# Gate matrices of the dense tokens by indirect adding transfers instead of one-hot products, and low halves of U tiles on VectorE

**Profiler page.** The page is one execution under the profiler, slowest core; times in us unless marked ns, Lnnn a source line. Parts: engine busy times, 40 slices in busy tenths (PEclk is TensorE's granted clock), DMA queues, the critical chain, the costliest instruction groups (busy, mean ns, idle before and its releaser), DMA issues.

```text
span 1719.3 us, 34685 instructions
## 1 busy us (share of the span) xinstructions
PE 1668.3 (97%) x13743; PEld 1527.0 (89%) x13743; DVE 1221.2 (71%) x3350; ACT 665.9 (39%) x1220; POOL 809.6 (47%) x683
## 2 busy tenths in 40 slices
PE   5999999999999999999999999999999999999996
PEld 2985688899999999999999999988888888888886
DVE  8989843199994899899898960266666666666654
ACT  2323443333333444444444444343333333333334
POOL 1200022345546344444434444567777777777730
PEclk8999999999999999999999999999999999999998
DMA  8555554578888799999999886789999999999971
GB/s 307 140 151 196 135 128 139 181 192 243 242 238 242 228 266 265 262 271 268 271 267 275 256 276 214 250 308 392 389 389 363 367 373 355 372 380 367 371 277 62
DMA packets 307714, 458.56 MB, mean 267 GB/s; under 512 B 27009, under 2 KB 217649, under 8 KB 305505
## 3 DMA queue, kind: packets, MB, share of 16 engines
q1 hardware_dynamic: 273648, 355.86, 65.4%
q0 software_dynamic: 33904, 100.48, 16.4%
HBM read 396.27 MB, written 127.10 MB: 304 GB/s over the span
## 4 chain that ended last, share of the span: by engine, by line
PE 89%; DVE 4%; ACT 2%; POOL 2%; DMA 1%; issue 1%; ACTq 0%; DVEq 0%; POOLq 0%
PE ps L2041 42%; PE ps L2075 25%; PE ps L1728 8%; PE ps L2014 5%; PE ps L2029 2%; POOL gathered_act L663 1%; PE ps L1660 1%; PE ps L1927 1%; DMA v_rows_ring<-v_rows,v_row_index 1%; PE ps L1982 1%; PE ps L1818 1%; DMA act_spill<-actr 0%; POOL v_rows_ring L672 0%; PE ps L1869 0%; PE ps L1898 0%
## 5 line engine op out<-in xcount | busy, mean ns | idle before, releaser
L2041 PE MATMUL ps<-h,hl 128*128 128x256 f32 (+1 forms) x6144 | 749.3, 283 | 0.0
L2041 PEld LDWEIGHTS ps<-h,hl 128*128 128x128 f32 x6144 | 740.9, 188 | 0.1
L884 ACT ACTIVATE hl<-raw 128x512 fp32r<-128x512 f32 x512 | 321.9, 630 | 661.0 <-PE ps L2041 444.3
L655 POOL TENSOR_TENSOR hl<-raw,hl 128x512 fp32r<-128x512 f32 x260 | 363.1, 1398 | 431.1 <-ACT hl L884 430.8
L2075 PEld LDWEIGHTS ps<-WH,hl 128*128 128x128 f32 x3072 | 473.6, 188 | 40.3 <-issue 38.6
L2075 PE MATMUL ps<-WH,hl 128*128 128x336 f32 x3072 | 488.0, 318 | 1.3 <-ACT actr L917 1.3
L1592 DVE TENSOR_TENSOR hl<-raw,hl 128x512 fp32r<-128x512 f32 x252 | 175.8, 698 | 207.8 <-ACT hl L884 206.7
L663 POOL DMA_INDIRECT gathered_act<-act_spill,act_index x184 | 215.3, 1170 | 62.9 <-issue 56.0
L1521 DVE TENSOR_SCALAR ohB<-iota_half,selT,gate_pieces 128x128 f16<-128x128 f16 x672 | 231.0, 384 | 0.0
L672 POOL DMA_INDIRECT v_rows_ring<-v_rows,v_row_index x184 | 178.3, 969 | 85.2 <-issue 48.9
L1519 DVE TENSOR_SCALAR ohA<-iota_half,selT 128x128 f16<-128x128 f16 x336 | 134.5, 400 | 24.0 <-PE ps L2029 22.0
(11 more groups left out here) (309 smaller groups left out, 1273.8 us busy)
## 6 DMA issues: line engine op xcount, KB each, us to landing
raw<-in_u SPq DMA_DIRECT2D x128, 512.0 KB
v_rows<-in_v SPq DMA_DIRECT2D x128, 512.0 KB, 5.8
raw<-in_v SPq DMA_DIRECT2D x128, 512.0 KB
act_spill<-actr SPq DMA_DIRECT2D x128, 260.0 KB, 3.2
raw<-in_w_ada SPq DMA_DIRECT2D x64, 512.0 KB
gate_spill<-stage SPq DMA_DIRECT2D x21, 1024.0 KB, 7.9
hring<-act_spill SPq DMA_DIRECT2D x128, 168.0 KB
gbp<-gate_spill SPq DMA_DIRECT2D x16, 1344.0 KB, 8.3
```

Of the source, the lines that this page charges most:

```text
L655: pool.tensor_tensor(hl[:, n % 2, 1, c], raw[:, n % NRAW, c], hl[:, n % 2, 0, c].bitcast(F32), ALU.subtract).then_inc(s_wlo, 1)
L884: act.activation(hl[:, n % 2, 0, c], raw[:, n % NRAW, c], ACT.Copy).then_inc(s_whi, 1)
L2041: last = pe.matmul(ps[:, 2 * (m % 2) + h, 0:b - a], hl[:, m % 2, w, q * P:(q + 1) * P], h2[:, r, q, a:b], start=q == 0 and (w, r) == (0, 0 ...
```

**Timings so far.**

| | before |
|---|---|
| time, median of 3 runs | 1722.38 us (1720.83 to 1723.45) |
| span of the profiled execution | 1719.3 us |
| TensorE matmuls busy | 1668.3 us (97%) |
| VectorE busy | 1221.2 us (71%) |
| ScalarE busy | 665.9 us (39%) |
| GpSimd busy | 809.6 us (47%) |
| HBM traffic | read 396.27 MB, written 127.10 MB |

**Task.**

```python
idx = jnp.take_along_axis(cand_i, pos, axis=-1)      # i1 * 128 + i2
g = jax.nn.softmax(top_s, axis=-1)                   # over the 16 of a head
ub = jnp.take(u_tab, ib, axis=0)
vb = jnp.take(v_tab, ib, axis=0)
act = jax.nn.gelu(jnp.einsum('tkd,td->tk', ub, xb))
out = jnp.einsum('tk,tkd->td', gb * act, vb)
```

**Patch.** The gate matrices are no longer made of one-hots. A DRAM tensor `gates` (expert row, expert column, token; 22 MB) is filled with zeros by 16 transfers, issued on the sync queue behind the loads of 16 of the 28 dense weight tiles of the earlier part. VectorE computes for each token and selected expert the place of its gate, and GpSimd issues one indirect transfer with `compute_op=add` for each of 3 token tiles x 128 selections, one 4-byte element per partition; it waits after every 16 (one head) until they have landed. The softmax and its exponentials are now made tile by tile. GpSimd makes the low halves of the first 13 U tiles only; VectorE makes all others, laid between the parts of the selection. The gates are loaded in another layout, the selection of the gathered tokens is transposed after step 83 instead of 118, and the wait behind step 120 is on the adding transfers.

```diff
-        gpd = nc.dram_tensor("gate_spill", [NB, P, NGS, JB * GBLK], F32, kind="Internal").ap()
+        gpd = nc.dram_tensor("gates", [P, NK, ND], F32, kind="Internal").ap()
+EXP_AT = {13: 0, 29: 1, 44: 2, 59: 3, 75: 4}
+LOW_POOL = 13
-GCH = 119
+GCH = 84
 PRE = 120
+ZCH = 8
+ZFIRST = 8
...
                 load(n)
+                if n in SPLIT and ZFIRST <= SPLIT.index(n) < ZFIRST + NK // ZCH:
+                    if SPLIT.index(n) == ZFIRST:
+                        sp.wait_ge(s_zs, 1)
+                    z = ZCH * (SPLIT.index(n) - ZFIRST)
+                    sp.dma_start(gpd[:, z:z + ZCH, :].rearrange("p n (h t) -> p (n h) t", h=2),
+                                 rstd[:, 0:ND // 2].rearrange("p (o t) -> p o t", o=1).broadcast_to([P, 2 * ZCH, ND // 2]))\
+                        .then_inc(s_zero, 16)
...
             def load_gates(b):
-                sp.dma_start(GBP[b % 2][:, :, :, :].rearrange("p k j t -> p (k j t)"),
-                             gpd[b].rearrange("p k n -> p (k n)")).then_inc(s_gl[b % 2], 16)
+                sp.dma_start(GBP[b % 2][:, :, :].rearrange("p j t -> p (j t)"),
+                             gpd[:, b * JB:(b + 1) * JB, :].rearrange("p j t -> p (j t)")).then_inc(s_gl[b % 2], 16)
...
             for m in range(NK):
-                sp.wait_ge(s_wlo, 2 * (m + 1))
+                lows_ready(sp, m, 2)
                 peer_tile(m + NRAW)
...
-                while GBLK * (stored + 1) <= tokens_before(m):
-                    sp.wait_ge(s_gev, SELC + GPB * (stored + 1))
-                    sp.dma_start(gpd[:, :, stored, :].rearrange("b p n -> p b n"),
-                                 stage[:, stored % 2].rearrange("p (b j) t -> p b (j t)", b=NB))\
-                        .then_inc(s_gst[stored % 2], 16)
-                    stored += 1
                 if m == PRE:
                     for i in range(HR):
                         sp.wait_ge(s_hst[i], 16 * (m // HR))
-                    for i in range(2):
-                        sp.wait_ge(s_gst[i], 16 * ((NGS + 1 - i) // 2))
+                    sp.wait_ge(s_gsc, 16 * TPD * NSEL)
                     for j in range(4):
                         load_act(j)
...
-            for n in range(2):
+            for n in range(LOW_POOL):
                 for half in range(2):
                     low_half(n, half)
-            for m in range(NK):
-                for half in range(2):
-                    low_half(m + 2, half)
-                if m == NK - 2 - VG:
-                    pool.wait_ge(s_idx, 1)
-                    pool.wait_ge(s_vrow, 16 * NK)
-                if 0 <= m - (NK - 2 - VG) < VG:
-                    for c in range(NGT):
-                        gather_v(m - (NK - 2 - VG), c)
+
+            def add_gates(t, h):
+
+                a, b = TILES[t]
+                for k in range(h * TOPK, (h + 1) * TOPK):
+                    pool.indirect_dma_start(gpd.rearrange("i n (t o) -> (i n t) o", o=1),
+                                            bass.IndirectOffsetOnAxis(ap=place[0:b - a, t, k:k + 1], axis=0),
+                                            selv[0:b - a, t, 2, k:k + 1], None, compute_op=ALU.add).then_inc(s_gsc, 16)
+
+            pool.wait_ge(s_zero, 16 * (NK // ZCH))
+            for t in range(TPD):
+                pool.wait_ge(s_plc, t + 1)
+                for h in range(HEADS):
+                    after(pool, s_gsc, 16 * TOPK * (t * HEADS + h))
+                    add_gates(t, h)
+            pool.wait_ge(s_gsc, 16 * TPD * NSEL)
+            pool.wait_ge(s_idx, 1)
+            pool.wait_ge(s_vrow, 16 * NK)
+            for g in range(VG):
+                for c in range(NGT):
+                    gather_v(g, c)
...
             for m in range(NK):
                 peer_hi(m + 2, 0)
-                while BURST * (copied // 2 + 1) <= tokens_before(m) + 3 and 4 * copied < ND and m >= GATE0:
-                    gate_copy(copied)
-                    copied += 1
                 peer_hi(m + 2, 1)
                 activation(m)
...
-            def select(t, passed):
+            made = [LOW_POOL * 2]
+
+            def lows(count, until=2 * (NK + 2)):
+
+                for _ in range(count):
+                    if made[0] < until:
+                        low_half(made[0] // 2, made[0] % 2)
+                        made[0] += 1
+
+            def low_half(n, half):
+
+                c = slice(512 * half, 512 * half + 512)
+                dve.wait_ge(s_whi, 2 * n + half + 1)
+                dve.tensor_tensor(hl[:, n % 2, 1, c], raw[:, n % NRAW, c], hl[:, n % 2, 0, c].bitcast(F32),
+                                  ALU.subtract).then_inc(s_vlo, 1)
+
+            def select(t, between, early):
...
                         top16(v16[A, h, s, :], i16[A, h, s, :], sc[A, t, 2 * h + s, :], NK)
-                        passed(0.026 * (2 * h + s + 1))
+                        if (2 * h + s) % 4 != 3:
+                            between(1)
+                        if 2 * h + s == 4:
+                            early()
...
+            def gate_places(t):
+
+                A = slice(0, size(t))
+                link(dve.scalar_tensor_tensor(late[A, :], selv[A, t, 0, :], float(NK), selv[A, t, 1, :], ALU.mult, ALU.add))
+                link(dve.tensor_scalar(late[A, :], late[A, :], float(ND), float(TILES[t][0]), ALU.mult, ALU.add))
+                dve.tensor_scalar(place[A, t, :], late[A, :], token[A, 0:1], None, ALU.add).then_inc(s_plc, 1)
+
+            def gates_of(t):
+
+                lows(2 * (EXP_STEP[t] + 2) - made[0])
+                softmax(t)
+                if t < TPD:
+                    gate_places(t)
+
+            for t in range(NTT):
+                select(t, (lambda count: None) if t < 1 else lows, (lambda: gates_of(t - 1)) if t else lambda: None)
+                exponents_in(t)
+            gates_of(NTT - 1)
+            lows(2 * (GCH + 2) - made[0])
...
-            one_hots_until(OHR)
-            for t in range(TPD, NTT):
-                select(t, lambda share: one_hots_until(OHR + int((t - TPD + share) / (NTT - TPD) * (ND - OHR))))
-            one_hots_until(ND)
...
-            for j in range(JB):
-                weigh(j)
-                if j:
-                    low(j - 1)
+            lows(2 * (PRE + 4) - made[0])
+            for k_ in range(JB // 2):
+                lows(2)
+                if k_:
+                    low(2 * k_ - 2)
+                weigh(2 * k_)
+                if k_:
+                    low(2 * k_ - 1)
+                weigh(2 * k_ + 1)
+            lows(2)
+            low(JB - 2)
             low(JB - 1)
+            lows(2)
...
-                    if slot_token(m, q) is not None and slot_token(m, q) % BURST == BURST - 1:
-                        burst(slot_token(m, q) // BURST)
```

More of the change, by code:

```diff
@@ L55 @@
 NB = NK // JB
-GBLK = 16
 TPD = 3
@@ L63 @@
 NGA = GT // NGT
[L64 to L71, removed]
-GCH = 119
+EXP_AT = {13: 0, 29: 1, 44: 2, 59: 3, 75: 4}
+LOW_POOL = 13
+GCH = 84
 PRE = 120
+ZCH = 8
+ZFIRST = 8
+EXP_STEP = {t: m for m, t in EXP_AT.items()}
 AFTER_SCAN = 37
@@ L162, in build @@
         raw = sb(base, "raw", [P, NRAW, RAW])
+        token = sb(base, "token_of_partition", [P, 1])
         ps = base.enter_context(nc.psum_tensor("ps", [P, 8, 512], F32))
@@ L230, in build @@
             actr = sb(tk, "actr", [P, HR, T])
-            selT = sb(tk, "selT", [P, 3, T])
+            selT = sb(tk, "selT", [P, 3, NG])
             idv = sb(tk, "v_row_index", [P, NG], U32)
@@ L235, in build @@
             ga = sb(tk, "gathered_act", [P, NG])
-            iota_h = sb(tk, "iota_half", [P, P], HALF)
             Wd = sb(tk, "Wd", [P, 2, NGT, 32])
-            gp = sb(tk, "gate_pieces", [P, NP, ND])
-            gp16 = sb(tk, "gate_high_half", [P, ND], HALF)
             with ExitStack() as tp:
@@ L251, in build @@
                     selv = sb(ts_, "selv", [P, NTT, 3, NSEL])
-                    ohA = sb(ts_, "ohA", [P, OHR, P], HALF)
-                    ohB = sb(ts_, "ohB", [P, OHR, NP, P], HALF)
+                    place = sb(ts_, "gate_place", [P, TPD, NSEL], U32)
                     with ExitStack() as e1:
@@ L263, in build @@
                 sb(tp, "queries_place", [P, 2 * KD * T + HEADS * NK])
-                with ExitStack() as ss:
-                    stage = sb(ss, "stage", [P, 2, NK, GBLK])
                 sc = sb(tp, "sc", [P, NTT, 2 * HEADS, NK])
@@ L276, in build @@
                 wf = sb(cs, "wf", [P, 2, ND])
-                gbp0 = sb(cs, "gbp0", [P, NGS, JB, GBLK])
+                gbp0 = sb(cs, "gbp0", [P, JB, ND])
                 WH0 = sb(cs, "WH0", [P, 2, JB, ND], F32R)
-                gbp1 = sb(cs, "gbp1", [P, NGS, JB, GBLK])
+                gbp1 = sb(cs, "gbp1", [P, JB, ND])
         WHL = (WH0, WH1)
@@ L367, in build @@
         s_hst = [sem(f"activation_stored_{i}") for i in range(HR)]
[L368 to L371, removed]
+        s_zero = sem("gates_zeroed")
+        s_zs = sem("zeros_written")
```

(139 more changed lines are left out.)

**Forecast.** TensorE was taken to bound the kernel: 1722 - 39 = 1683 us for a clean removal. With 3 us of stalls, 1 or 2 us for zero writes and a late end of 5 to 10 us, it predicted 1692 us, range 1681 to 1735.

**Effect.** The edit cost 10.3% of the run time.

The kernel after takes 1899.15 us (median of 4 runs, 1898.23 to 1899.97), the kernel before 1722.91 us (4 runs): a ratio of 1.1028, 95% interval 1.1013 to 1.1044. The change costs 176 us, where 30 us less was forecast.

What follows compares the result with a forecast made beforehand.

Steps and rivals of the forecast that it cites:

- The gain on TensorE: In steps 38 to 111, removing 42 bursts of gate matmuls saves 38 us, and transposes about 1 us.
- VectorE's double duty: Selection with 29 low halves laid into it takes 83 us against 84 us for 14.5 steps; 3 us of stalls.
- The zero writes: Filling 22 MB with zeros before 340 us may cost 1 or 2 us more.
- The adds: On GpSimd, 384 adding transfers in 24 groups, priced as gathers plus landing, take 550 to 660 us, ending at 980 to 1090 us.
- The way to the other side: Adds land slowly, end near 1150 us and hold loading about 95 us: kernel 1775 us; chance of slower overall 0.20.
- Size of the margin: Adds begin near 430 us; the sync queue waits for them behind step 120, near 1045 us; likely late end 5 to 10 us.

**Why the prediction was wrong: the price of an add.**

The main cause of the outcome: GpSimd issues 384 adding transfers, each dearer to it than was counted, and the last is issued by 1266 us where the sync queue stops for them at 1057 us. The queue stands for 210 us, no U tile is loaded behind it, and TensorE is idle for 206.7 us. With half of the adds that wait is gone and the kernel takes 1691.2 us, 29 us less than before.

Point by point:

- **The gain on TensorE: right.** The prediction took 38 us for the gate matmuls between U products and 1 us for transposes. With half of the adds, U products up to the first V product took 747.6 us (349.5 to 1097.1) against 782.8 us before. That is 35 us net, and 5.6 us more went to short waits.
- **VectorE's double duty: right, its stalls a little small.** It said that selection and low halves just fit, with 3 us of stalls. With half of the adds TensorE's short waits for low halves were 5.6 us.
- **The zero writes: too small.** The prediction took 1 or 2 us. Added alone to the kernel before they cost 0.45% (8 us), and the stage started 7.2 us late.
- **The adds: this step failed.** The prediction priced an add as an indirect gather, 1.23 to 1.47 us with its issue, and each group of 16 at 3 to 4 us for landing, 550 to 660 us in all from 430 us. An add took 1.55 us with 128 rows or 1.41 us with 80, plus 0.30 us between two: 693 us before any wait. All 384 took 830 us from 436 us. Landing was the smaller part and rightly sized: without the waits between heads the adds took 758 us, so a wait is worth 3.1 us, and the kernel still took 1827.7 us (1 run). With plain writes in place of adds, GpSimd spent 0.97 us on one of 128 rows and 0.91 us on one of 80 (medians), 412 us in place of 615 us on all, and the kernel took 1702.5 us (1 run). So the gather was the right model for a scatter, and the wrong one for an adding scatter.
- **The way to the other side: its form was right, its price too low.** Late adds that hold the queue was the case named there, with 1.5 us for an add, 720 us for all and 1775 us for the kernel. The adds took 110 us more than even that. The stated range ended at 1735 us, below this case. It also made 105 us of lateness (1150 against 1045 us) into 95 us of holding without a reason; measured, 210.3 us at the queue became 206.7 us of idle time on TensorE.
- **Size of the margin.** The queue stops 621 us after the first add starts (1057.3 against 436.2 us); the prediction had 615 us there. The whole forecast hung on whether the adds fit in; the floor of 693 us says no.

The sum of the spans: 7.2 us ahead of the stage, 35 us gained in it (782.8 to 747.6 us), 209.5 us lost at the wait (206.7 us idle and nearly 3 us while the first products after it ran slower), and 2.6 us less behind it give 179 us, as the spans do (1898.2 - 1719.3). What the last 2.6 us are was not followed.

GpSimd's software writes the descriptors of its transfers, one pair for each operation of a DMA engine, says the Trainium skill in "DMA: Bandwidth & Descriptors", section "SWDGE vs HWDGE vs iDMA". The traces count packets and show no descriptors; more packets do go with more time in them: 144 packets and 1.55 us for an add of 128 rows, 96 and 1.41 us for one of 80 rows, 32 and 0.97 or 0.91 us for a plain write of the same elements. But the time is not in proportion: 112 packets more cost 0.58 us with 128 rows, and 64 more still cost 0.51 us with 80. So the number of packets alone does not set the time: these figures suggest that most of the 0.5 to 0.6 us comes with the adding whatever the packets are. No run separates the two.

Whether another place of the wait in the queue would have helped was not tried. The V products need the gates in any case. With the U products done near 1097 us, as with half of the adds, they would have waited for adds that end at 1266 us, so some 170 us of the loss would have stayed; that is an estimate.

**What to carry to other kernels.**

Where a change puts a long series of small operations on an engine that was free, work out its floor (count x (time + gap)) and hold it against the moment when the next stage asks for it; that comes before all else in the forecast. Price an operation by a row of the same form: an indirect gather says what an indirect plain write costs, but not what an adding one does. If only gathers are at hand, let the range reach to where the series no longer fits, since from there each us is lost nearly in full (here 206.7 of 210.3 us). When the profile puts an engine's idle time down to its neighbour, follow the chain back to the queue: a wait placed in an in-order queue holds the loads of all that come after it.

**What the runs showed of the hardware.**

- An adding indirect transfer of one element per partition leaves as 144 packets with 128 rows (36864 for 256) and as 96 with 80 rows (12288 for 128), a plain one as 32 with either. It costs GpSimd 1.55 against 0.97 us with 128 rows, 1.41 against 0.91 us with 80. While they ran, the adds took 16 to 17% of the DMA engines' time, the plain writes 1.4%.
- From the last add of a head to the first of the next GpSimd was idle for 3 to 6 us (once 1.75 us) while the DMA engines had a share of 0.98 to 1.00, and for 1.5 to 1.7 us once they had little else to move. The page "DMA: Bandwidth & Descriptors" of the Trainium skill, section "Anatomy of one DMA — SWDGE (gpsimd) path", puts the fixed cost at about 2.0 us, mostly the receipt of the write; the wait among idle DMA engines is a little below that, the one among full ones one and a half to three times as long.
- VectorE's large operations with two inputs (92x2048, 2.28 us) lengthened adds from 1.55 to 2.6 or 3.5 us; its reduction, with one input, did not. The low halves, which have two inputs too but last only 0.69 us, left most adds at 1.55 us. Timeline of the kernel after, both engines:

```profile
751.89 2.28 DVE L968 TENSOR_TENSOR eq<-rf,iota 92x2048 f32<-92x2048 f32 x1
...
752.07 3.53 POOL L662 DMA_INDIRECT gates<-selv,gate_place  x1 [0.30 <-issue]
...
754.82 2.28 DVE L968 TENSOR_TENSOR eq<-eq,i16f 92x2048 f32<-92x2048 f32 x1
...
755.90 2.62 POOL L662 DMA_INDIRECT gates<-selv,gate_place  x1 [0.30 <-issue]
...
758.34 2.28 DVE L1454 TENSOR_REDUCE selv<-eq 92x128 f32<-92x2048 f32 x1
...
758.83 1.55 POOL L662 DMA_INDIRECT gates<-selv,gate_place  x1 [0.30 <-issue]
```

  All lengthening of adds is small here: GpSimd's 615.0 us on adds are 38 us over 256 x 1.55 + 128 x 1.41 = 577 us. The Trainium skill ("SBUF — State Buffer", section "Who interferes with whom") says that a VectorE instruction with two inputs in SBUF contends with a GpSimd instruction that reads SBUF, and that a reduction never contends on this chip; the rows of the large operations and of the reduction agree, while those of the low halves mostly show no delay.
- TensorE's granted clock was full (1.00, 2.4 GHz) until it fell idle at 1078.8 us, 0.50 (1.2 GHz) from 1085 us on while it stood still, and still 0.50 from 1285.5 to 1290 us, right after its restart: the first 21 U products there took 4.50 us, 214 ns each against 120 at 1.00. The last 144 U products took 20.06 us together.
